# Attention scores as two rounded products of stacked high and low parts, with group steps and loads reordered

**Trace summary.** The page is one execution under the profiler, slowest core; times in us unless marked ns, Lnnn a source line. Parts: engine busy times, 40 slices in busy tenths (PEclk is TensorE's granted clock), DMA queues, the critical chain, the costliest instruction groups (busy, mean ns, idle before and its releaser), DMA issues. The chain is left out here.

```text
span 1911.6 us, 32343 instructions
## 1 busy us (share of the span) xinstructions
PE 1740.0 (91%) x10567; PEld 1518.1 (79%) x10568; DVE 1100.9 (58%) x1800; ACT 1068.1 (56%) x1704; POOL 371.2 (19%) x448
## 2 busy tenths in 40 slices
PE   6988997799999996999926999999999999999997
PEld 5888896588888875888825888888888888888886
DVE  4454454566666673333543866888857567564551
ACT  3565675756666562111122866888857666565561
POOL 1000001122222222000072222222222222222221
PEclk9999998899999997999967999999999999999998
DMA  8333434643333316655555987999987879677651
GB/s 296 137 133 144 155 154 100 220 133 133 130 127 128 108 56 202 218 200 184 176 155 177 333 284 253 357 367 364 369 269 261 277 253 325 204 241 231 191 182 28
DMA packets 172584, 394.48 MB, mean 206 GB/s; under 512 B 17961, under 2 KB 44033, under 8 KB 172513
## 3 DMA queue, kind: packets, MB, share of 16 engines
q1 hardware_dynamic: 155448, 350.81, 52.1%
q0 software_dynamic: 16960, 42.92, 9.1%
q10 hardware_dynamic: 120, 0.03, 0.0%
HBM read 309.49 MB, written 93.90 MB: 211 GB/s over the span
## 5 line engine op out<-in xcount | busy, mean ns | idle before, releaser
L2259 DVE TENSOR_TENSOR ring_w_lo<-ring_raw,ring_w_hi 128x1024 fp32r<-128x1024 f32 x380 | 444.6, 1218 | 120.8 <-ACT ring_w_hi L2209 120.8
L2209 ACT CAST ring_w_hi<-ring_raw 128x1024 fp32r<-128x1024 f32 x372 | 370.7, 1047 | 0.0
L2327 PE MATMUL moe_U_ps<-ring_w_hi,moe_x_hi 128*128 128x256 f32 x752 | 215.0, 286 | 0.0
L2331 PE MATMUL moe_U_ps<-ring_w_hi,moe_x_lo 128*128 128x256 f32 x752 | 211.6, 281 | 0.0
L2330 PE MATMUL moe_U_ps<-ring_w_lo,moe_x_hi 128*128 128x256 f32 x752 | 211.1, 281 | 0.0
L1300 PE MATMUL J_ps<-h_area,w_hi 128*128 128x256 f32 x512 | 154.3, 301 | 10.8 <-ACT gel L646 6.0
L818 ACT ACTIVATE att_buf<-att_buf,neg_max 128x384 f32<-128x384 f32 (+1 forms) x128 | 77.0, 602 | 138.0 <-DVE neg_max L1190 137.6
L2327 PE MATMUL moe_Y_ps<-ring_w_hi,moe_h_hi 128*128 128x512 f32 x376 | 151.8, 404 | 0.0
L2327 PE MATMUL moe_G_ps<-ring_w_hi,moe_x_hi 128*128 128x512 f32 x376 | 149.5, 398 | 2.5 <-DVE moe_x_lo L2264 2.5
L2331 PE MATMUL moe_Y_ps<-ring_w_hi,moe_h_lo 128*128 128x512 f32 x376 | 149.3, 397 | 0.0
L2330 PE MATMUL moe_G_ps<-ring_w_lo,moe_x_hi 128*128 128x512 f32 x376 | 149.2, 397 | 0.0
(11 more groups left out here) (312 smaller groups left out, 4057.8 us busy)
## 6 DMA issues: line engine op xcount, KB each, us to landing
ring_raw<-in_w_gate SPq DMA_DIRECT2D x64, 1024.0 KB, 7.3
ring_raw<-in_w_up SPq DMA_DIRECT2D x64, 1024.0 KB, 6.6
ring_raw<-in_w_down SPq DMA_DIRECT2D x64, 1024.0 KB, 9.0
x_in<-in_x SPq DMA_DIRECT2D x16, 512.0 KB, 5.2
s_h_hi<-h_area SPq DMA_DIRECT2D x16, 512.0 KB, 2.7
s_h_lo<-h_area SPq DMA_DIRECT2D x16, 512.0 KB, 4.0
h_area<-s_h_hi SPq DMA_DIRECT2D x16, 512.0 KB, 4.7
h_area<-s_h_lo SPq DMA_DIRECT2D x16, 512.0 KB, 5.5
```

Source lines behind the costliest of these rows:

```text
L2209: nc.scalar.copy(w_hi[:, n, :], raw[:, n, :]).then_inc(w_hi_ready, 1)
L2259: nc.vector.tensor_tensor(w_lo[:, n, :], raw[:, n, :], w_hi[:, n, :], ALU.subtract).then_inc(w_ready, 1)
L2327: leading = nc.tensor.matmul(out, hi, w_hi[:, slot, cols], start=first, stop=False)
L2331: return nc.tensor.matmul(out, lo, w_hi[:, slot, cols], start=False, stop=last)
```

**Starting point.**

| what | before |
| --- | --- |
| time, median of 3 runs | 1918.94 us (1917.8 to 1922.18) |
| time of the profiled execution | 1913.18 us |
| its span | 1911.6 us |
| PE busy | 1740.0 us (91%) |
| PEld busy | 1518.1 us (79%) |
| DVE busy | 1100.9 us (58%) |
| ACT busy | 1068.1 us (56%) |
| POOL busy | 371.2 us (19%) |
| mean granted clock | 0.968 |

**Task.**

```python
h = rmsnorm(x, ln1); proj = h @ w_in                 # q 512, k 128, v 128, xr 512, gr 512
q = rmsnorm(q, q_norm) * 64 ** -0.5                  # 8 heads of 64
k = rmsnorm(k, k_norm)                               # 2 key heads of 64
s = q @ k.T + bias                                   # per head, 128 queries x 3 blocks of 128 keys
p = exp(s - max(s, sink)); attn = (p / (sum(p) + exp(sink - max))) @ v
xc = conv4(xr); r, i = sigmoid(xc @ w_a + b_a), sigmoid(xc @ w_i + b_i)      # two directions
a = exp(-8 r softplus(-lam)); u = sqrt(1 - a * a) * i * xc
lru = (scan(a_f, u_f) + reverse_scan(a_b, u_b)) * gelu(gr)
x = x + concat(rmsnorm(attn), rmsnorm(lru)) @ w_out
x = x + hierarchical_moe(rmsnorm(x))                 # 32 experts, 2 for each token
```

**Change tried.** Scores: `q_row` and `k_row` hold each head's 64 columns twice, so that a transpose gives a head in rows 0 to 63 and again in rows 64 to 127 (eight transposes for q where there were four, two for k where there was one). `kT` holds for each key head the high part in the upper 64 rows and the low part in the lower 64. `qT_hi` is the rounded q in both halves, `qT_lo` the rest. A score is `qT_hi` by `kT` plus `qT_lo` by `kT`, two fp32r products. ScalarE makes the high parts (`high_q`, `high_k`), VectorE the low ones (`low_q`, `low_k`). The last step of scaling and transposing q of the second tile moves into the attention stage.

Group steps: on ScalarE the root of the scan comes after `gelus` and the second copy of xr, and the first gate's sigmoids come before the next square of x; on VectorE `inputs` comes after both halves of the convolution; the loads of x are issued before the stores of h. All of `w_out` is loaded during the attention stage, after the last projection, where before one half was loaded at its start and the other in the mix stage. In the attention stage `backward_inputs` comes one head earlier.

```diff
-                    nc.tensor.matmul(S_ps[i % 2][:, c0:c1], qT[par][:, i, :], kT[:, bass.ds(k0 + c0, c1 - c0)],
-                                     start=True, stop=True).then_inc(scores_done, 1)
+                    nc.tensor.matmul(S_ps[i % 2][:, c0:c1], qT_hi[par][:, i, :], kT[:, i // QPK, keys], start=True, stop=False)
+                    nc.tensor.matmul(S_ps[i % 2][:, c0:c1], qT_lo[par][:, i, :], kT[:, i // QPK, keys],
+                                     start=False, stop=True).then_inc(scores_done, 1)
...
-                    if i == 2 and prev_q:
-                        transpose_q(t - 1, b)
+                    if i == 3 and prev_q:
+                        transpose_q(t - 1, b, s.half)
...
-                    if i == 6 and proj:
-                        transpose_k(t, s.half)
+                    if i == 5 and proj:
+                        transpose_k(t)
...
-            def transpose_q(t, al):
+            def transpose_q(t, al, kept):
                 wait(pe, q_scaled, t + 1)
-                wait(pe, qT_ready, 2 * t)
                 wait(pe, al_ready, al)
-                for j in range(QPK):
-                    last = nc.tensor.transpose(T_view[:, j, :], q_row[:, j, :, :].rearrange("p g d -> p (g d)"), ident[:, :])
+                wait(pe, kT_ready, t + 1)
+                wait(pe, sq_kept, kept)
+                for h in range(HEADS):
+                    last = nc.tensor.transpose(T_view[:, h, :], q_row[:, h, :, :].rearrange("p a d -> p (a d)"), ident[:, :])
                 last.then_inc(q_turned, 1)
...
                 nc.vector.tensor_tensor(
-                    q_row[:, :, :, :].rearrange("p j g d -> p g j d"),
-                    Q_ps[:, :].rearrange("p (g j d) -> p g j d", g=GROUPS_KV, d=HD),
-                    q_rstd[:, :].rearrange("p (g j) -> p g j", g=GROUPS_KV)[:, :, :, None]
-                    .to_broadcast([P, GROUPS_KV, QPK, HD]), ALU.mult).then_inc(q_scaled, 1)
+                    q_row[:, :, :, :],
+                    Q_ps[:, :].rearrange("p (h d) -> p h d", d=HD)[:, :, None, :].to_broadcast([P, HEADS, 2, HD]),
+                    q_rstd[:, :, None, None].to_broadcast([P, HEADS, 2, HD]), ALU.mult).then_inc(q_scaled, 1)
...
-            def copy_qT(t, par):
-                wait(dve, q_turned, t + 1)
+            def low_q(t, par):
+                wait(dve, qh_ready, t + 1)
                 wait(dve, scores_done, 8 * (t - 1))
-                for g in range(GROUPS_KV):
-                    part = slice(g * HD, (g + 1) * HD)
-                    nc.vector.tensor_scalar(qT[par][part, g * QPK:(g + 1) * QPK, :], T_view[part, 0:QPK, :],
-                                            q_scale[part, 0:1], None, ALU.mult).then_inc(qT_ready, 1)
+                nc.vector.scalar_tensor_tensor(qT_lo[par][:, :, :], T_view, q_scale[:, 0:1], qT_hi[par][:, :, :],
+                                               ALU.mult, ALU.subtract).then_inc(qT_ready, 1)
+
+            def low_k(t):
+                wait(dve, kh_ready, t + 1)
...
+                nc.vector.scalar_tensor_tensor(at, kT_view[part, :, :], k_gain[part, 0:1], at,
+                                               ALU.mult, ALU.subtract).then_inc(kT_ready, 1)
...
-            def copy_kT(t):
+            def high_k(t):
                 wait(act, k_turned, t + 1)
...
+            def high_q(t, par):
+                wait(act, q_turned, t + 1)
+                wait(act, scores_done, 8 * (t - 1))
+                nc.scalar.activation(qT_hi[par][:, :, :], T_view, ACT.Copy, scale=q_scale[:, 0:1]).then_inc(qh_ready, 1)
...
                 copy_xr(g, 0)
-                if back:
-                    root(k)
                 if following:
                     high_h(2 * g + 2)
                 if front:
                     gelus(m)
                 copy_xr(g, 1)
+                if back:
+                    root(k)
+                if front:
+                    gate(m, 0)
                 if following and 2 * g + 4 < NT:
                     square_x(2 * g + 4)
...
                 if front:
-                    gate(m, 0)
                     gate(m, 1)
...
                 if following:
-                    store_h(2 * g + 2)
                     if 2 * g + 4 < NT:
                         load_x(2 * g + 4)
+                    store_h(2 * g + 2)
...
-            for n in range(MC):
-                sp.dma_start(w_out_raw[:, n, :], io["w_out"][n * P:(n + 1) * P, :]).then_inc(w_out_in, 16)
...
+                if edge == NT - 2:
+                    sp.wait_ge(kv_mm, NT)
+                    sp.wait_ge(q_mm, NT)
+                    for n in range(2 * MC):
+                        sp.dma_start(w_out_raw[:, n, :], io["w_out"][n * P:(n + 1) * P, :]).then_inc(w_out_in[n], 16)
```

More of the change, by code:

```diff
@@ L102, in norm_root, with stage_branches @@
     nc.gpsimd.tensor_tensor(out, out, minus_half, ALU.pow).then_inc(rstd, 1)
-def stage_branches(nc, io, scr, keep, w_lo_tail, w_out_raw, w_out_in):
+def stage_branches(nc, io, scr, keep, w_tail_raw, w_lo_tail, w_out_raw, w_out_in):
     sems = []
@@ L121, in stage_branches @@
         NROWS = NPAR * LC + DC + 2
+        h_area = [sb(f"h_area{i}", [P, 2, 2, DC * P], F32R) for i in range(2)]
         ident = sb("ident", [P, P])
@@ L151, in stage_branches @@
         gates = sb("gates", [P, 4, LC, P])
-        h_area = [sb(f"h_area{i}", [P, 2, 2, DC * P], F32R) for i in range(2)]
         kv_hi = sb("kv_hi", [P, DC, 2 * KW], F32R)
@@ L181, in stage_branches @@
         att_buf = sb("att_buf", [P, 6, KEYS])
-        q_row = sb("q_row", [P, QPK, GROUPS_KV, HD])
+        q_row = sb("q_row", [P, HEADS, 2, HD])
         q_sq = sb("q_sq", [P, QW])
@@ L186, in stage_branches @@
         a_lo = sb("a_lo", [P, QW // P, P], F32R)
-        qT = [sb(f"qT{i}", [P, HEADS, P]) for i in range(2)]
-        kT = sb("kT", [P, S])
-        k_row = sb("k_row", [P, KW])
+        qT_hi = [sb(f"qT_hi{i}", [P, HEADS, P], F32R) for i in range(2)]
+        qT_lo = [sb(f"qT_lo{i}", [P, HEADS, P], F32R) for i in range(2)]
+        k_row = sb("k_row", [P, GROUPS_KV, 2, HD])
         k_sq = sb("k_sq", [P, KW])
         h_b = xc
+        kT = w_lo_tail[:, :, :].rearrange("p c n -> p (c n)").rearrange("p (g s) -> p g s", s=S)
         params = par_cols[:, 0:NPAR * LC].rearrange("p (k c) -> p c k", c=LC)
@@ L196, in stage_branches @@
         sq = x_pad[:, :, :, :].rearrange("p a c n -> p (a c n)")[:, 0:LC * GRP].rearrange("p (c n) -> p c n", n=GRP)
-        w_raw = [w_raw_head[:, c, :] if c < DC - MC else w_out_raw[:, c - (DC - MC), :] for c in range(DC)]
+        w_raw = [w_raw_head[:, c, :] if c < DC - MC else w_tail_raw[:, c - (DC - MC), :] for c in range(DC)]
         w_lo = [w_lo_head[:, c, :] if c < DC - MC else w_lo_tail[:, c - (DC - MC), :] for c in range(DC)]
@@ L218, in stage_branches @@
         Q_ps, KV_ps = J_ps[0], J_ps[1][:, 0:2 * KW]
-        SQ_ps = T_ps[:, 1, P:P + 2 * HD]
+        SQ_ps = T_ps[:, 1, 0:2 * HD]
+        kT_view = T_view[:, QPK:QPK + GROUPS_KV, :]
         ident_in = sem("ident_in")
@@ L279, in stage_branches @@
         h_in = [sem(f"h_in{i}") for i in range(2)]
-        qT_zeroed = sem("qT_zeroed")
         q_mm = sem("q_mm")
@@ L295, in stage_branches @@
         k_turned = sem("k_turned")
+        qh_ready = sem("qh_ready")
+        kh_ready = sem("kh_ready")
         qT_ready = sem("qT_ready")
@@ L443, in step @@
                 if following:
-                    store_h(2 * g + 3)
                     if 2 * g + 5 < NT:
                         load_x(2 * g + 5)
+                    store_h(2 * g + 3)
                 if front:
@@ L534, in _ @@
             sp.wait_ge(l_stored, 32 * NGRP + 32)
-            sp.wait_ge(w_out_in, 16 * MC)
         @block.gpsimd
@@ L557, in _ @@
                 root_x(u)
-            pool.wait_ge(branch_mm, BLOCKS)
-            for i in range(2):
-                nc.gpsimd.memset(qT[i][:, :, :], 0.0).then_inc(qT_zeroed, 1)
             def root_q(t):
@@ L738, in square_k @@
                 nc.scalar.copy(v_all[:, bass.ds(t * KW, KW)], KV_ps[:, KW:2 * KW]).then_inc(v_ready, 1)
-            def copy_kT(t):
+            def high_k(t):
                 wait(act, k_turned, t + 1)
-                nc.scalar.activation(kT[:, bass.ds(t * P, P)], T_view[:, QPK, :], ACT.Copy,
-                                     scale=k_gain[:, 0:1]).then_inc(kT_ready, 1)
+                nc.scalar.activation(kT[:, :, t * P:(t + 1) * P] if isinstance(t, int) else kT[:, :, bass.ds(t * P, P)],
+                                     kT_view, ACT.Copy, scale=k_gain[:, 0:1]).then_inc(kh_ready, 1)
+            def high_q(t, par):
+                wait(act, q_turned, t + 1)
+                wait(act, scores_done, 8 * (t - 1))
+                nc.scalar.activation(qT_hi[par][:, :, :], T_view, ACT.Copy, scale=q_scale[:, 0:1]).then_inc(qh_ready, 1)
             last = NGRP - 1
@@ L751, in _ @@
             square_k(0)
+            gate(last, 0)
             square_q(0)
-            gate(last, 0)
+            high_k(0)
```

(111 more changed lines are left out.)

**Forecast.** TensorE was taken to set the pace in the attention stage, busy 48.92 of 50 us. The sum was 1918.9 - 26 (scores) - 6 (group steps) - 3 (w_out) = 1884 us, expected between 1868 and 1902 us.

**After the run.** Faster: a run takes 1.6% less time than it did.

The changed kernel takes 1888.01 us (median of 4 runs, 1885.52 to 1890.05), the kernel before 1918.49 us in the same comparison. The ratio is 0.9836, with a 95% interval of 0.982 to 0.9852: 30.5 us faster.

A forecast was written before the change was run, and what follows sets the result against it.

The forecast's parts named there:

- 26 us for the scores: Attention stage: about 31 us saved over fourteen inner and two shorter edge tiles, less 5 us for waits.
- The group steps: Group steps: moving sigmoids and gelu ahead returns about a third of TensorE's 14.6 and 6.0 us waits, counted as 6 us.
- that third: Group steps: share of TensorE's waits for sigmoids (14.6 us) and gelu (6.0 us) expected back.
- The root and the scan come later: Group steps: named as the drawback of moving sigmoids and gelu ahead, within a net gain of 6 us.
- TensorE's work for the scores: Attention stage: 2.8 us saved a tile of eight heads, 0.7 us added by transposes, net 2.1 us a tile.
- The pair: Attention scores: two rounded products of 384 columns at some 0.17 us each take 0.35 us, against 0.70 us for plain float32.
- The q transposes: Attention stage: four took 0.60 us, 0.15 us each; four more for q and one for k add 0.7 us a tile.
- The chain behind the scores: Attention stage: extra VectorE and ScalarE work makes some waits between scores, probabilities and projections show; 5 us taken off.
- The prediction's premise for this term: Attention stage: a tile of 21 us shrinks to 19, taking VectorE from 65% to nearly 78% busy.
- The loads of w_out: Start of the output stage: the second half of w_out is fetched ahead of it, counted as 3 us.

**Why the total was right and its parts were not.**

The main cause of the measured outcome is the reordering of the group steps. Alone, on the kernel before, it made 27.0 of the 30.5 us (1891.03 us beside 1917.99). The new scores with the moved loads of w_out, alone, made 1.2 us (1916.75 beside 1917.99), and about 3 us on top of the reordering (1891.03 to 1888.01). The prediction gave 1884 us and a range of 1868 to 1902, and 1888.01 us was measured, but its sum was 26 us for the scores, 6 for the group steps and 3 for w_out. Two terms were wrong by over 20 us each, with opposite signs; that the total came within 4 us of the measured time was luck.

**The group steps: 6 us forecast, 27 measured.** The prediction took TensorE's waits of 14.6 us for the sigmoids and 6.0 us for gelu and expected a third of them back. The step that failed is that third: it was guessed, not followed to what held the sigmoids up. Before the change ScalarE stood idle for 6.78 us for an x transfer while sigmoids whose products had begun at 106.39 us stood behind the square of that x, until 113.61. There were 40.6 us of such waits in six places. The x transfer was late because SyncE issued it, at 104.68 us, behind a store that waits for VectorE. Issuing the loads first, with the order of all computing engines as it was, gave 21.2 us (1897.97 beside 1919.13); the new order of ScalarE and VectorE with the late loads gave 25.5 us (1893.64 beside 1919.13). Both remove the same wait in two ways, and the second also removes the wait for gelu. In 60 to 250 us TensorE went from 172.47 us busy to 190.00, so nearly all of the wait came back and not a third. The Trainium skill, in "TensorE: Matmul & The Clock Gate", section "Architectural detail: the array is 16× 32×32, not 1× 128×128", says that ScalarE and VectorE take their instructions in strict order. The trace agrees: the 6.78 us wait held up work that needed nothing of it.

**The root and the scan come later.** The prediction took this as a cost. None showed: TensorE did not wait between 60 and 250 us, and from the first gate products of the last group to the first score the kernel with the two engines' new order took 31.9 us, the kernel before 31.8.

**TensorE's work for the scores: 2.1 us a tile forecast, 1.6 to 1.9 found.** The float32 product of 384 keys held TensorE for 0.70 us. The pair was to hold it for 0.35 us and held it for 0.43: the first took 0.26 us, the second 0.17, as estimated. The Trainium skill, in "FP8 and Floating Point Precision", section "TensorE Precision Notes", says that a true float32 product takes four passes. The second product of the pair against the float32 one, 0.17 to 0.70 us, agrees. The q transposes were mis-sized from a duration: four had held TensorE for 0.36 us from the first's start to the next product's (548.51 to 548.87), not 0.60, and eight hold it for 0.79. So the transposes of q add 0.43 us and that of k about 0.1 us by the same measure, against 8 x 0.27 = 2.2 us saved: 1.6 us a tile. Over two whole tiles (from the transposes of q of one tile to those of the next but one) TensorE's busy time fell from 47.33 to 43.60 us, 1.9 us a tile. The rows: the kernel before, the changed kernel, the changed kernel where its clock fell, and the kernel with one copy turned round on ScalarE, of which more below (PE, PEld, DVE, ACT, POOL, PE clock, DMA share, GB/s):

```profile
523.20:571.60 48.40, 47.33 (x308) 39.56 (x307) 32.00 (x85) 29.13 (x73) 11.32 (x8) 1.00 0.39 129
```

```profile
554.40:600.70 46.30, 43.60 (x318) 40.18 (x316) 33.84 (x83) 31.33 (x75) 10.44 (x8) 1.00 0.41 136
```

```profile
411.40:459.70 48.30, 45.50 (x319) 41.86 (x318) 34.75 (x83) 31.34 (x75) 10.44 (x8) 0.96 0.42 139
```

```profile
525.90:571.10 45.20, 43.87 (x318) 40.28 (x317) 34.76 (x83) 31.44 (x75) 10.46 (x8) 1.00 0.42 139
```

**The chain behind the scores: 5 us taken off, more than twice that lost.** The prediction foresaw waits but undersized them. At a tile's end ScalarE waited for the maximum of head 7 (2.17 us in one tile) and only then copied the transposed probabilities of head 5, for which TensorE waited in turn, 20.7 us between 380 and 700 us where it had been 3.7. In two tiles TensorE's idle time rose from 1.1 us (48.40 less 47.33) to 2.7 us (46.30 less 43.60): 0.8 us a tile, by estimate 11 us over fourteen inner tiles, and falls of the clock came on top. Putting that copy ahead of the exponentials, no work changed, brought the kernel to 1875.09 us, 13 us less, and two tiles to 45.2 us with 1.3 us idle: 3.2 us below the kernel before. So TensorE's work had shrunk nearly as counted, and this wait kept the gain from showing. That the extra passes of q on the two other engines caused a part of it is likely, but was not tried by itself. The prediction's premise for this term was off as well: it took a tile for 21 us, where two took 48.4, and VectorE for nearly 78% busy, where it was 73% (33.84 of 46.30 us).

**What stood nowhere in the sum: the start of the attention stage.** With the reordering in both kernels, the first score came at 324.9 us with the new scores and at 320.1 us without. TensorE waits there 4.7 us for the scaled q of the first tile, for which the kernel before did not wait. Rows of the changed kernel, then of the kernel before:

```profile
297.58 0.47 ACT L664 ACTIVATE r_f<-S_ps,par_cols 128x256 f32<-128x256 f32 x1
...
299.02 0.61 ACT L735 ACTIVATE q_sq<-J_ps 128x512 f32<-128x512 f32 x1
...
300.50 2.68 DVE L997 TENSOR_TENSOR_SCAN h_f<-a_t,carry_f,u_t 128x256 f32<-128x256 f32 x4
...
305.21 1.97 PE L1344 MATMUL T_ps<-ident,q_row 128*128 128x128 f32 x8 [4.68 <-DVE q_row L1062]
```

```profile
319.76 0.60 ACT L732 ACTIVATE q_sq<-J_ps 128x512 f32<-128x512 f32 x1 [7.15 <-PE J_ps L1389]
...
321.82 0.47 ACT L662 ACTIVATE r_f<-S_ps,par_cols 128x256 f32<-128x256 f32 x1
...
324.75 0.66 PE L1327 MATMUL T_ps<-ident,q_row 128*128 128x128 f32 x4
```

The doubled width is the small part of it: scaling takes 1.23 us where it took 0.68. The changed kernel also, by edits that the printed diff leaves out, puts the square of this q behind the sigmoids of a gate (299.02 behind 297.58), where it had stood ahead of them (319.76 ahead of 321.82), and the low part of k ahead of the scaling; VectorE's sum of the squares, the scan behind it and the scaling all come later by that. No run tried this order by itself. The wait of 3.4 us ahead of the first score, just after the low part of k is made, stands where the kernel before waited 3.0 us for `qT`.

**The loads of w_out: 3 us forecast, none that can be told from the spread.** From the first product of the output stage to the end the profiled executions took 1175.8 us before and 1174.8 after. Four executions with the old loads took from 1173.9 to 1179.4 us for the same part. TensorE's waits between 700 and 800 us for the tiles and for w_out's low part did fall, from 14.0 to 10.3 us. This part was not run by itself.

**The clock.** The granted clock, 1.00 from 400 to 700 us before, fell to 0.83 between 450 and 460 us in the changed kernel, right after TensorE's wait of 1.54 us at 449.81; the two tiles there took 48.3 us instead of 46.4. It fell a second time after a wait of 1.55 us at 498.10, and those two tiles took 48.3 us too, so that the two falls cost 3.8 us of this execution. After an equal wait at 592.77 us it stayed at 1.00. Between 400 and 650 us it fell in each of the three kernels with 14.3 to 14.8 us of these waits there, and in none of the five with under 3 us of them. So most of the 11 us by which the turned copy shortened the stage (368.9 to 357.6 us) is the wait itself, and by estimate some 4 us of it the falls that went with it. Extra products in the last two tiles went with a clock of 1.00 instead of 0.63 to 0.83 and with no different time (1888.63 us); what the clock costs there stays open.

**What to carry to other kernels.**

When an engine waits for another, look at what that other one waited for just before: sigmoids that TensorE needed stood behind a square that needed only a late transfer, and either the transfer issued first or the engines' order turned, the sigmoids ahead of the square, brought more than 20 us. Work taken off the busiest engine is worth its time only as far as the chain through the others keeps up; the new waits at the fixed places of the order (here the end of each tile) show which instruction to turn round. Size held time by the distance of starts, for added work as for removed work, since the recorded durations of matmuls overlap.

**What the runs showed of the hardware that was not expected.**

- The first rounded product behind float32 work held TensorE 0.09 us longer than those that follow: 0.26 us and then 0.17 us with 384 columns, 0.32 us (555.15 to 555.47) and then 0.23 us with 512.
- A wait of 1.5 us was followed by a fall of the granted clock in two places (450 and 498 us) and by none in another (593 us) of the same execution. The stretch of the changed kernel right after the first of these waits, and the one that holds the last (PE, PEld, DVE, ACT, POOL, PE clock, DMA share, GB/s):

```profile
450.00:460.00 10.00, 9.89 (x66) 9.44 (x66) 6.64 (x14) 5.24 (x15) 5.89 (x3) 0.83 0.46 158
590.00:600.00 10.00, 8.46 (x69) 7.93 (x67) 7.28 (x20) 6.29 (x18) 6.36 (x3) 1.00 0.56 202
```
